# GpSimd's subtraction for a mixer weight chunk: one instruction of 1024 columns, or four of 256

### What is the reference?

```python
def layer(x, pos, gla_s0, swa_fn, p):
    x = x + 0.5 * swiglu(rmsnorm(x, n1), ffn1_gu, ffn1_down)
    h = rmsnorm(x, n_mix)
    qg, kg, vg, rg, a_low, qs, ks, vs = jnp.split(h @ w_in, offs, axis=-1)
    log_a = jax.nn.log_sigmoid(a_low @ w_a2 + b_a) / GATE_NORM
    o_g, s_new = gla_chunked(qg * GLA_DK ** -0.5, kg, vg, log_a, gla_s0)
    o_g = o_g * lax.rsqrt(jnp.mean(o_g * o_g, axis=-1, keepdims=True) + EPS) * gla_g * jax.nn.silu(rg)
    o_s, k_keep, v_keep = swa_fn(rope_partial(qs, pos), rope_partial(ks, pos), vs, sinks)
    o_s = rmsnorm(o_s, swa_g)
    x = x + jnp.concatenate([o_g, o_s], axis=-1) @ w_out
    x = x + 0.5 * swiglu(rmsnorm(x, n2), ffn2_gu, ffn2_down)
    return x, s_new, k_keep, v_keep
```

### What was edited?

For the chunks with index 10 to 33 of a layer (the mixer's, from its fifth on) GpSimd's subtraction is issued as four instructions of 256 columns. All four write the same slot in order, and the last one signals `lo_ready`. The mixer's first four chunks and the feed-forward chunks keep one instruction of 1024 columns. Nothing else differs.

```diff
             def low(l, p):
                 pool.wait_ge(hi_ready, l * PL_LAYER + p + 1)
-                pool.tensor_tensor(w_lo[:, p % RING, :], w_raw[:, p % RAW, :], w_hi[:, p % RING, :].bitcast(F32),
-                                   ALU.subtract).then_inc(lo_ready, 1)
+                parts = 4 if PL_MIX + RING <= p < PL_H1 else 1
+                for q in range(parts):
+                    cols = slice(q * KT * P // parts, (q + 1) * KT * P // parts)
+                    ins = pool.tensor_tensor(w_lo[:, p % RING, cols], w_raw[:, p % RAW, cols],
+                                             w_hi[:, p % RING, cols].bitcast(F32), ALU.subtract)
+                ins.then_inc(lo_ready, 1)
```

### What did one profiled run look like?

One profiled execution on the slowest core, in us unless ns is written; L12 is line 12 of the kernel. 1 busy time (PEld: TensorE's weight loads), 2 busy tenths in 40 slices (PEclk: granted clock), 3 DMA queues, 4 the chain that ended last, 5 costly groups with the idle time before them and its releaser, 6 DMA issues.

```text
span 1968.0 us, 40741 instructions
## 1 busy us (share of the span) xinstructions
PE 1916.1 (97%) x15466; PEld 1885.9 (96%) x15466; DVE 1348.1 (69%) x2492; ACT 1104.2 (56%) x2234; POOL 1093.6 (56%) x811
## 2 busy tenths in 40 slices
PE   5999999999999999999999999999999999999997
PEld 5999999998989999999999999999988899999997
DVE  7976677576373986678578757865773658856774
ACT  4664566636344665466656646664452466646662
POOL 3666566732225666566766656665322266655663
PEclk9999999999999999999999999999998999999998
DMA  4233223421213232322323333324212222232331
GB/s 139 82 111 105 92 92 103 136 92 54 89 44 111 76 103 95 105 98 94 100 82 103 103 97 103 101 89 141 76 46 97 79 80 94 95 110 87 104 109 59
DMA packets 92114, 185.65 MB, mean 94 GB/s; under 512 B 12880, under 2 KB 22768, under 8 KB 91376
## 3 DMA queue, kind: packets, MB, share of 16 engines
q1 hardware_dynamic: 84096, 170.04, 26.3%
q10 hardware_dynamic: 7824, 13.00, 1.9%
HBM read 178.09 MB, written 6.95 MB: 94 GB/s over the span
## 4 chain that ended last, share of the span: by engine, by line
PE 91%; DVE 6%; issue 1%; ACT 1%; DMA 1%; POOL 0%; DVEq 0%; POOLq 0%; ACTq 0%; SPq 0%
PE ps L817 55%; PE ps L777 22%; PE ps L826 7%; PE ps L1048 1%; PE ps L1037 1%; PE ps L805 1%; PE ps L1020 1%; DVE h_end L1712 0%; PE ps L1195 0%; PE ps L797 0%; DVE h_end L1715 0%; DVE st L2079 0%; PE ps L1059 0%; DVE qS L2305 0%; PE ps L1158 0%
## 5 line engine op out<-in xcount | busy, mean ns | idle before, releaser
L817 PE MATMUL ps<-rhs,w_hi 128*128 128x272 f32 x4256 | 806.1, 289 | 0.7 <-ACT a_buf L1429 0.7
L817 PEld LDWEIGHTS ps<-rhs,w_hi 128*128 128x128 f32 x4256 | 670.0, 188 | 2.2 <-ACT a_buf L1429 0.9
L817 PE MATMUL ps<-rhs,w_lo 128*128 128x272 f32 x2128 | 614.1, 289 | 0.0
L654 POOL TENSOR_TENSOR w_lo<-w_raw,w_hi 128x512 fp32r<-128x512 f32 x272 | 351.3, 1297 | 252.8 <-ACT w_hi L1319 252.7
L817 PEld LDWEIGHTS ps<-rhs,w_lo 128*128 128x128 f32 x2128 | 402.4, 189 | 0.0
L648 POOL TENSOR_TENSOR w_lo<-w_raw,w_hi 128x1024 fp32r<-128x1024 f32 x80 | 190.7, 2386 | 371.7 <-ACT w_hi L1263 356.6
L817 PE MATMUL ps<-act_c,w_hi 128*128 128x272 f32 x1792 | 354.5, 289 | 1.1 <-DVE h_mid L1753 0.8
L654 POOL TENSOR_TENSOR w_lo<-s_tmp,w_hi 128x512 fp32r<-128x512 f32 x216 | 282.9, 1322 | 33.4 <-ACT w_hi L1319 33.1
L817 PEld LDWEIGHTS ps<-act_c,w_hi 128*128 128x128 f32 x1792 | 287.8, 188 | 1.8 <-DVE h_mid L1753 1.2
L777 PE MATMUL ps<-h_mid,w_hi 128*128 128x272 f32 x1600 | 278.7, 292 | 0.0
L817 PE MATMUL ps<-act_c,w_lo 128*128 128x272 f32 x896 | 258.3, 288 | 0.0
(11 more groups left out here) (293 smaller groups left out, 3195.2 us busy)
## 6 DMA issues: line engine op xcount, KB each, us to landing
w_raw<-stream SPq DMA_DIRECT2D x380, 256.0 KB, 2.9
w_raw<-stream SPq DMA_DIRECT2D x80, 512.0 KB, 3.3
g_buf<-stream SPq DMA_DIRECT2D x52, 256.0 KB, 2.7
pl_raw<-stream SPq DMA_DIRECT2D x64, 192.0 KB, 2.7
x<-xT ACTq DMA_DIRECT2D x8, 272.0 KB, 5.9
y_d<-x SPq DMA_DIRECT2D x8, 272.0 KB, 2.1
s<-s_d ACTq DMA_DIRECT2D x2, 1024.0 KB, 5.7
s_s_d<-s ACTq DMA_DIRECT2D x2, 1024.0 KB, 5.4
```

What stands on the lines that cost most here:

```text
L654: pool.tensor_tensor(operand(w_lo, j, half), source(op, s, half), operand(w_hi, j, half).bitcast(F32), ALU.subtract).then_inc(pool_low, 1)
L817: ins = pe.matmul(bank(s, at), w[:, k * P:(k + 1) * P], moving[:, k, side, r, :], start=fresh and k == 0 and w is hi and side == 0, stop=k ...
```

### What were the times without the change?

| | before |
|---|---|
| median time | 1969.33 us (1969.11 to 1970.34) |
| profiled execution | 1969.81 us, span 1968.0 us |
| TensorE matmul busy | 1916.1 us (97%) |
| VectorE busy | 1348.1 us (69%) |
| ScalarE busy | 1104.2 us (56%) |
| GpSimd busy | 1093.6 us (56%) |
| mean granted TensorE clock | 0.992 of full |
| the chain that ended last | 91% TensorE, 6% VectorE, 0% GpSimd |
| stretch 384 to 605 us (mixer of layer 0) | TensorE 212.19 of 221.00 us busy, VectorE 136.24, ScalarE 94.76, GpSimd 65.29 |
| stretch 1395 to 1610 us (in layer 1) | TensorE 206.49 of 215.00 us busy, VectorE 121.26, ScalarE 102.82, GpSimd 70.25 |

### Did it help?

The edit hardly moved the run time (-0.24%).

With the four pieces the kernel takes 1964.8 us (median of 20 runs, 1962.93 to 1966.66), against 1969.28 us for the kernel before (20 runs). The ratio is 0.9976 (95% interval 0.9970 to 0.9983): 4.5 us, or 0.24%, faster. The forecast was 1968.1 us with a range of 1965.6 to 1970.3 us, and 0.84 for "within 0.2%". The direction held; the gain was nearly four times the 1.2 us forecast, and the time fell under the range.

The account below looks back on a forecast made before the run. TensorE was taken to bound the mixer. Gains of 0.5 and 0.1 us per layer in shorter VectorE holds gave 2 x 0.6 = 1.2 us off 1969.33, or 1968.1 us, range 1965.6 to 1970.3.

Parts of the forecast that it names:

- TensorE bounds the mixer: From 384 to 605 us TensorE is busy for 212.19 of 221.00 us, with none of its waits there on GpSimd.
- GpSimd's extra time is off its path: Mixer chunks: four pieces take 3.01 us in place of 2.39, 0.6 us later for each of 48 chunks, none reaching TensorE.
- VectorE is let in between queued pieces: Beside GpSimd's subtraction, VectorE is held for one 0.75 us piece instead, so the first instruction is done about 1.4 us earlier.
- The danger named in the forecast: Queued pieces leave VectorE no opening; holds grow 0.6 us, costing 2 to 5 us, up to 1974 us; chance of slower 0.05.
- the two counted gains: Per layer, VectorE waits of TensorE: 0.5 us of a 2.7 us wait, 0.1 us of a 0.4 us; at most 1.4 us and 0.4 us.
- a small term: TensorE's 0.4 us wait behind the other held VectorE instruction: 0.1 us gained per layer.
- the wait for the low part of the mixed heads: TensorE's 2.7 us wait on VectorE in the mixer: 0.5 us gained per layer after later pieces take part back.

### Why the direction was right and the size wrong

**The main cause.** Before the change, three of GpSimd's 24 later subtractions per mixer (chunks 14, 20 and 29 of a layer) run just when VectorE has to start an instruction with two inputs in SBUF, and TensorE soon waits for what follows it. A whole subtraction lasts 2.38 us and VectorE is held until it ends. With four pieces of about 0.7 us it gets in after each. With only these three chunks split the kernel took 1965.95 us against 1969.92 us, 4.0 us of the 4.5 us that all 24 gave and the same within noise; with the other 21 split and these three whole it took 1969.59 us, no gain. With nothing split, and two of the three started only when VectorE was past its instructions, it took 1963.88 us. So the held time is the cause, and in these runs the number and size of GpSimd's instructions matter only through it.

The Trainium skill, "SBUF — State Buffer", section "Who interferes with whom", says that a VectorE instruction with two SBUF inputs contends with a GpSimd instruction that reads SBUF. By its section "SBUF: two separate sides" the shared ports are an exclusive lock: whichever of the two starts first has them for the whole instruction, and the other fully blocks. The trace agrees: 2.19 us for 4 columns, which take 0.17 us with GpSimd idle. The section "Who interferes with whom" also says that an instruction with at most one SBUF input, outside the two-port modes, does not contend; here VectorE's reduction over 1024 columns of one SBUF input takes 1.22 us under GpSimd's subtraction and without it.

**Right: TensorE bounds the mixer, and GpSimd's extra time is off its path.** The forecast said that GpSimd's longer work would not reach TensorE, and put 3.01 us on four pieces, from a fixed cost of 208 ns for each. Undisturbed they took 2.80 us, so each further instruction costs about 0.14 us ((2.80 - 2.38) / 3). With VectorE taking turns they took up to 4.36 us. No wait of TensorE for GpSimd appeared in the mixer, and with the 21 other chunks per layer split and these three whole the ratio was 1.0001.

**Right: VectorE is let in between queued pieces.** The danger named in the forecast, that four queued pieces leave no opening and each hold grows by 0.6 us, did not come: VectorE's product beside chunk 29 took 1.11 us in place of 2.76.

**Wrong by a missing term: the wait for `a_buf`, 1.17 us per layer, of which 1.05 us came back.** The forecast counted only waits that the list puts down to VectorE, 0.5 + 0.1 us per layer. The list also had 1.2 us before TensorE's product of probabilities and values, released by a ScalarE copy into `a_buf`. That copy was late only because ScalarE takes its work in order: the exponentials ahead of it waited 1.41 us for the softmax statistics, and the statistics stood behind the tiny VectorE instruction that took 2.19 us. The forecast had that very instruction in its rows and followed it to the 0.4 us wait behind it, not to this one. Put at nothing, the term was missing from the range too, whose lower end was the whole of the two counted gains, 1.4 + 0.4 us per layer. The kernel before, these steps in order of time:

```profile
468.17 2.19 DVE L2079 TENSOR_TENSOR st<-st,nsk 128x4 f32<-128x4 f32 x1
470.40 0.16 DVE L2080 TENSOR_TENSOR st<-st,lp 128x4 f32<-128x4 f32 x1
...
470.60 0.51 ACT L1542 ACTIVATE sq_buf<-sq_buf,st 128x256 f32<-128x256 f32 x1 [1.41 <-DVE st L2080]
...
472.68 0.57 ACT L1552 ACTIVATE a_buf<-ps 128x512 f32<-128x512 f32 x1
...
473.30 0.66 PE L1048 MATMUL ps<-a_buf,vs_tok 128*64 128x128 f32 x8 [1.17 <-ACT a_buf L1552]
```

**Wrong sign of a small term.** For TensorE's next wait, 0.43 us for VectorE's copy of an attention output into `qS`, the forecast booked 0.1 us of gain. It grew to 0.95 us, a loss of 0.52: TensorE arrives about 1.05 us earlier, but VectorE's copy only about half of that. GpSimd's last piece, put off by the turn of a VectorE scan, ends at 471.91 us, and until then it holds another instruction of 4 columns on the way to that copy, which takes 0.62 us in place of 0.16. With the subtraction moved away instead, the wait was 0.2 us.

**Mis-sized: the wait for the low part of the mixed heads, 0.5 us forecast, 1.10 us measured per layer.** The forecast had the first held instruction end 1.4 us earlier and gave back 0.9 us of it, as the next one would meet the next piece. Counted from GpSimd's start, the first ended after 1.30 us in place of 2.96, so 1.66 us earlier, and the low part behind it after 2.48 us in place of 3.59, so 1.11 us earlier: only 0.55 us was given back. Two pieces, 0.73 us each when undisturbed, had to pass in place of one instruction of 2.38 us; their sum, not the length of one piece, is what VectorE meets. That is why two halves of 512 columns gained nothing in the trace, and no clear gain in time (1969.21 us against 1969.92): two halves are the whole.

**Missing: 0.30 us per layer for `g_buf`**, behind a third held instruction, beside chunk 14, which the forecast did not count. It took 1.41 us before and 0.45 us after.

Together: 1.05 + 1.10 + 0.30 - 0.52 = 1.93 us per layer, 3.9 us for two, against 4.5 us measured (3.3 to 5.9 by the interval) and 4.0 us with only the three chunks split. The other 0.6 us is within the interval. In the pair of profiled executions, which differ by 5.0 us, about 0.6 us lies at the end of the program, where TensorE's granted clock was at its lower level for some 2 us less; that did not follow the split, as the same stretch began 13.0 us ahead of the end with three chunks split and 11.6 us ahead with none split and two moved. The forecast stayed near "no change" because it priced the waits by the engine that the list names; the waits of 1.17, 1.10 and 0.30 us per layer all stood in the trace before.

### What carries over to other kernels?

When one engine holds another, look for each held instruction (a tiny one that takes microseconds shows it best), and follow it to every wait behind it, also through a third engine that works in order; the releaser named in a list of waits is only the last link. Splitting the holder lets one instruction in per piece, so here it paid when fewer dependent instructions were held in a row than there were pieces: with four pieces the kernel gained, with two it showed no gain. Starting the holder after the sensitive stretch is better still where it has slack: with two chunks per layer moved by 5.3 and 5.7 us the kernel gained 6.0 us, against 4.0 us with the three chunks split on the same chip.

### What did the runs show of the hardware?

GpSimd and VectorE take turns instruction by instruction even where GpSimd has all its pieces queued without a wait between them: beside chunk 20 two VectorE instructions of 4 columns, with two inputs in SBUF each, took 0.66 us one behind the other beside pieces of 0.73 and 0.74 us, where 0.17 us is enough with GpSimd idle, and GpSimd's last two pieces stretched to 1.29 and 1.71 us while VectorE had its turn. A further GpSimd instruction on the same data cost only about 0.14 us (2.80 us for four of 256 columns, 2.38 us for one of 1024). Both are known here for this subtraction and these VectorE instructions; other kinds were not tried.
